# Reordering the first normalisation and the S5 power squarings in a hybrid decoder step

## What was changed

It reorders work and moves some waits; no operation is added, and one that loads the root table writes another column of a scratch tile.

- ScalarE: the six squares of group 1 go ahead of the eight of group 0, the root of group 1 ahead of the sine and cosine, and the root and the copied spread of group 0 come two k-blocks earlier.
- VectorE: the sum of group 1's squares goes ahead of the first add of group 0, all three adds of group 0 go ahead of the split of x, and the reciprocal of group 0 comes after three k-blocks where it came after five.
- TensorE: in the pairs of `u`, the small products that sum the squares or spread the root sit behind other k-blocks.
- GpSimd: the low half of unit 6 comes after `s5_squarings(1)`, where it came before it, and `s5_squarings(2)` comes before the low half of unit 7.

```diff
--- before.py
+++ after.py
@@ -650,7 +650,7 @@
 
         dve = nc.vector
         if i == 0:
-            dve.wait_ge(pq_done, KD)
+            dve.wait_ge(pq_done, SECOND_BY_ACT + KD)
         else:
             dve.wait_ge(x0_add, i)
         if i < 2:
@@ -670,13 +670,13 @@
     def x_second_sum_dve():
 
         dve, pairs = nc.vector, GT[:, 0:768].rearrange("p (k c) -> p k c", c=384)
-        dve.wait_ge(pq_done, KD + 4)
+        dve.wait_ge(pq_done, 4)
         dve.tensor_tensor(SQ[:, 0:2], SQ[:, 0:2], SQ[:, 2:4], ALU.add).then_inc(pq_used, 1)
         dve.wait_ge(s_xc[1], 128)
         dve.tensor_tensor(pairs, X0[:, 6:8, 384:768], X0[:, 6:8, 384:768], ALU.mult).then_inc(pq_used, 1)
         dve.wait_ge(pq_used, 2)
         dve.tensor_tensor(SQ[:, 0:2], SQ[:, 0:2], pairs, ALU.add).then_inc(pq_used, 1)
-        dve.wait_ge(pq_done, KD + SECOND_BY_ACT)
+        dve.wait_ge(pq_done, SECOND_BY_ACT)
         dve.wait_ge(pq_used, 3)
         dve.tensor_tensor(SQ[:, 0:2], SQ[:, 0:2], HF0[:], ALU.add).then_inc(pq_used, 1)
         dve.wait_ge(pq_used, 4)
@@ -1566,7 +1566,6 @@
         s5_rows()
         s5_squarings(0)
         gate_lows_counted()
-        split_apart(6)
         s5_squarings(1)
         u = 6
         while u < FFN + 2:
@@ -1585,8 +1584,9 @@
                 u += 1
                 continue
             if u == 6:
+                split_apart(6)
+                s5_squarings(2)
                 split_apart(7)
-                s5_squarings(2)
                 split_begun(8, TILE_END[6])
                 s5_squarings(3)
                 split_ended(8)
@@ -1815,9 +1815,9 @@
 
         pe.wait_ge(s_par, 16)
         u_pair(0, 0)
-        u_pair(2, 0, {6: lambda: x_sums_pe(1), 7: lambda: x_spread_pe(1)})
-        u_pair(0, 1, {2: lambda: x_sums_pe(0), 6: lambda: x_spread_pe(0)})
-        u_pair(2, 1, {3: lambda: x_sums_pe(2), 4: lambda: x_spread_pe(2), 5: lambda: bias_by_distance(0),
+        u_pair(2, 0, {4: lambda: x_sums_pe(1), 6: lambda: x_spread_pe(1)})
+        u_pair(0, 1, {0: lambda: x_sums_pe(0), 3: lambda: x_spread_pe(0)})
+        u_pair(2, 1, {3: lambda: x_sums_pe(2), 4: lambda: bias_by_distance(0), 5: lambda: x_spread_pe(2),
                       6: lambda: bias_by_distance(1)})
         u_pair(0, 2)
         u_pair(2, 2)
@@ -2457,18 +2457,18 @@
             x_plain_high_act(k)
         high_weights(2)
         high_weights(3)
+        x_squares_act(1, range(SECOND_BY_ACT))
         x_first_squares_act(range(KD))
-        x_squares_act(1, range(SECOND_BY_ACT))
+        x_root_act(1)
         act.wait_ge(red_ok, 1)
         nc.scalar.activation(SF("sin"), SF("r"), ACT.Sin)
         nc.scalar.activation(SF("cos"), SF("r2"), ACT.Sin).then_inc(sin_ok, 1)
-        nc.scalar.activation(SF("unused_root")[:, 1:2], ZERO[:], ACT.Sqrt)
-        x_root_act(1)
+        nc.scalar.activation(SF("unused_root")[:, 0:1], ZERO[:], ACT.Sqrt)
         for k in range(KD):
             x_split_act(k, k + 1)
-            if k == 3:
+            if k == 1:
                 x_root_act(0)
-            if k == 7:
+            if k == 5:
                 x_root_copy_act()
             x_squares_act(2, [k])
         evict_u(0, 1)
@@ -3018,15 +3018,14 @@
             tt(high_low(u)[1], WXR[:, u - 2, :], high_low(u)[0].bitcast(F32), ALU.subtract).then_inc(half_ok, 1)
         dve.wait_ge(den_ok, 1)
         nc.vector.reciprocal(SF("den"), SF("den")).then_inc(den_inv, 1)
+        x_second_sum_dve()
         x_first_add_dve(0)
-        x_second_sum_dve()
         x_recip_dve(1)
         x_first_add_dve(1)
-        x_split_dve(0, 2)
         x_first_add_dve(2)
-        x_split_dve(2, 5)
+        x_split_dve(0, 3)
         x_recip_dve(0)
-        x_split_dve(5, 8)
+        x_split_dve(3, 8)
         x_third_sum_dve()
         for j in range(2):
             evict_first_u_dve(j)
@@ -3062,6 +3061,7 @@
         combine(W_re, pdr, b_re, pdi, b_im, ALU.subtract)
         combine(W_im, pdr, b_im, pdi, b_re, ALU.add)
         dve.sem_inc(w_ok, 1)
+
         do(nc.vector.memset(HST[:], 0.0))
         dve.wait_ge(rows_ok, 2)
         combine(OFF_re, c_re, par, nc_im, pai, ALU.add)
```

## The computation

```python
def rmsnorm(x, w):
    xf = x.astype(jnp.float32)
    y = xf * lax.rsqrt(jnp.mean(xf * xf, axis=-1, keepdims=True) + EPS)
    return (y * w.astype(jnp.float32)).astype(x.dtype)
...
    h = rmsnorm(x, norm1_w)
    proj = h @ w_in          # columns: z, xBC, dt, u, q, k, v, 3 x 1024 gate columns
...
# s5_mixer(u = proj[..., OFF_U:OFF_Q], ...)
    lam = lax.complex(lam_re.astype(jnp.float32), lam_im.astype(jnp.float32))
    step = jnp.exp(log_dt.astype(jnp.float32))[:, None]
    a_bar = jnp.exp(lam * step)
    b_bar = ((a_bar - 1.0) / lam)[:, :, None] * lax.complex(b_re.astype(jnp.float32), b_im.astype(jnp.float32))
...
    a_cum, h = lax.associative_scan(lin_combine, (a_seq, bu), axis=1)
```

## Baseline

| | |
|---|---|
| median of 3 runs | 1687.9 us (1686.29 to 1688.27) |
| profiled execution, its own time | 1687.9 us |
| span of the profile | 1686.2 us |
| granted TensorE clock, mean | 0.996 |
| TensorE (PE) busy | 1651.7 us, 98% |
| VectorE (DVE) busy | 976.0 us, 58% |
| GpSimd (POOL) busy | 786.2 us, 47% |
| ScalarE (ACT) busy | 558.7 us, 33% |

### Its profile

One profiled execution on the slowest core, in us unless ns is written; L12 is line 12 of the kernel. 1 busy time (PEld: TensorE's weight loads), 2 busy tenths in 40 slices (PEclk: granted clock), 3 DMA queues, 4 the chain that ended last, 5 costly groups with the idle time before them and its releaser, 6 DMA issues. The chain is left out here.

```text
span 1686.2 us, 30852 instructions
## 1 busy us (share of the span) xinstructions
PE 1651.7 (98%) x12229; PEld 1600.4 (95%) x12229; DVE 976.0 (58%) x1649; ACT 558.7 (33%) x1247; POOL 786.2 (47%) x748
## 2 busy tenths in 40 slices
PE   7999999999999999999999999999999999999997
PEld 6999999999999998889899999999999999999997
DVE  6879811406535554777782289666665555744346
ACT  6432121342213332443420154343443333322233
POOL 5382122222321111141422325777777777787774
PEclk9999999999999999999999999999999999999998
DMA  5364462332233235434465531443433344966443
GB/s 208 83 128 136 112 201 88 92 89 91 87 93 102 89 130 149 145 123 131 137 206 191 163 114 51 169 162 145 152 141 141 141 167 167 362 227 268 162 185 103
DMA packets 96332, 245.85 MB, mean 146 GB/s; under 512 B 14384, under 2 KB 42800, under 8 KB 95944
## 3 DMA queue, kind: packets, MB, share of 16 engines
q1 hardware_dynamic: 74352, 174.48, 30.3%
q0 software_dynamic: 10256, 33.59, 6.7%
q10 hardware_dynamic: 11592, 35.96, 6.3%
HBM read 177.11 MB, written 66.65 MB: 145 GB/s over the span
## 5 line engine op out<-in xcount | busy, mean ns | idle before, releaser
L1686 PE MATMUL ps<-HL,WH 128*128 128x384 f32 (+1 forms) x1536 | 508.1, 331 | 14.0 <-DVE WL L2979 6.9
L1687 PE MATMUL ps<-HH,WL 128*128 128x384 f32 (+1 forms) x1536 | 497.3, 324 | 0.0
L1688 PE MATMUL ps<-HH,WH 128*128 128x384 f32 (+1 forms) x1536 | 496.3, 323 | 0.0
L1686 PEld LDWEIGHTS ps<-HL,WH 128*128 128x128 f32 x1536 | 289.4, 188 | 26.7 <-issue 17.2
L1687 PEld LDWEIGHTS ps<-HH,WL 128*128 128x128 f32 x1536 | 289.6, 189 | 0.3
L1688 PEld LDWEIGHTS ps<-HH,WH 128*128 128x128 f32 x1536 | 289.6, 189 | 0.0
L1344 POOL TENSOR_TENSOR WL<-WRAW,WH 128x1024 fp32r<-128x1024 f32 x59 | 144.4, 2448 | 240.8 <-DMA WH<-in_w 240.8
L1341 POOL DMA_DIRECT2D WH<-in_w x59 | 34.5, 585 | 359.9 <-PE ps L1688 358.4
L2979 DVE TENSOR_TENSOR X<-X,ps 128x528 f32<-128x528 f32 (+2 forms) x170 | 107.9, 656 | 155.3 <-PE ps L2279 104.4
L2979 DVE TENSOR_TENSOR RB<-RB,ps 128x528 f32<-128x528 f32 x60 | 42.1, 701 | 103.6 <-ACT RB L2894 86.0
L2368 ACT ACTIVATE GT<-ps 128x384 f32<-128x384 f32 (+1 forms) x72 | 33.2, 464 | 204.3 <-PE ps L1688 181.5
(11 more groups left out here) (468 smaller groups left out, 4267.0 us busy)
## 6 DMA issues: line engine op xcount, KB each, us to landing
WRAW<-in_w SPq DMA_DIRECT2D x74, 512.0 KB, 3.4
ffn_scratch<-STG SPq DMA_DIRECT2D x70, 528.0 KB, 3.2
WH<-in_w POOLq DMA_DIRECT2D x62, 512.0 KB, 4.6
SOP<-ffn_scratch SPq DMA_DIRECT2D x36, 528.0 KB, 8.0
gate_scratch<-GT ACTq DMA_DIRECT2D x24, 528.0 KB, 3.0
PX<-gate_scratch ACTq DMA_DIRECT2D x22, 528.0 KB, 4.3
HL<-ffn_scratch SPq DMA_DIRECT2D x22, 528.0 KB, 10.9
RAWB<-in_w SPq DMA_DIRECT2D x10, 1024.0 KB, 6.7
```

The source lines that it names most:

```text
L1686: nc.tensor.matmul(out, wh, rl, start=start, stop=False)
L1687: nc.tensor.matmul(out, wl, rh, start=False, stop=False)
L1688: return nc.tensor.matmul(out, wh, rh, start=False, stop=stop)
```

## A guess before measuring

The prediction took TensorE, at 98%, to set the pace: 1687.9 us less 1.5 for the norm plus 4.2 for unit 6's wait gives 1690.6 us, range 1684.8 to 1693.5, chances 0.22 faster, 0.43 within 0.2%, 0.35 slower.

## Measured

Run time went up by 0.61%.

| | before | after |
|---|---|---|
| median of 8 runs | 1688.09 us (1686.29 to 1689.78) | 1697.71 us (1693.83 to 1700.96) |
| ratio, 95% interval | | 1.0061 (1.005 to 1.0073) |
| profiled execution, its own time | 1687.9 us | 1695.86 us |
| span of the profile | 1686.2 us | 1694.2 us |
| mean granted TensorE clock of it | 0.996 | 0.992 |

The change costs 9.6 us by the medians; the two profiled spans differ by 8.0 us. The 13 spans of the changed kernel have a mean granted clock between 0.989 and 0.994, and the longer ones have the lower clock.

The account below looks back on a forecast made before the run.

Parts of the forecast that it names:

- the turn-taking and its end time: GpSimd's small operations pass one per 2.3 us VectorE operation, last to about 100 or 101 us; unit 6's subtraction to about 103.
- the length of the wait: TensorE's wait for unit 6's low half, needed near 97.8 us: some 4 us (3 to 5.5), 4.2 us in the sum.
- the discount: At unit 6, ready and needed times both shift with the gain, so the wait was put at some 4 us.
- no term for the clock: At unit 6's low half, the sum held only the wait, 4.2 us, and nothing for a lower TensorE clock.
- the gain of the norm: First projection: VectorE's denser splitting wins back 1.5 us of the 3.8 us TensorE waits for low halves of x.
- group 1's squares would not start sooner: ScalarE at the head: the last pieces of x land near 18 us; these squares began at 18.34 us before anyway.
- TensorE would wait 2 us for the sums: First projection: sums come only some 0.4 us sooner but are asked for two k-steps earlier, so TensorE waits about 2 us.

## Review

### Why the prediction was wrong

**Main cause.** The loss comes from the place of 24 small GpSimd operations (128x16) ahead of the low half of weight unit 6. Most of them run while VectorE does 128x2048 operations of 2.3 us, and the two engines take turns: nine small operations took 17.52 us. The low half was ready at 103.84 us, TensorE had been free for it from 97.56 us, waited 6.33 us, and then worked at half clock, which cost another 2.6 us in the profiled execution. The kernel went from 1688.09 to 1697.71 us, ratio 1.0061 (1.005 to 1.0073). With GpSimd's order alone changed it took 1693.18 us against 1687.74 (1.0039, 1.0023 to 1.0054); with the norm alone reordered 1688.83 against 1687.74 (not told apart); with the small operations in the same order but put into GpSimd's idle time, on the old norm, 1688.7 against 1687.83 (1.0005, 0.9995 to 1.0015).

**Right: the turn-taking and its end time.** The prediction read from the profile of before that small GpSimd operations pass one per VectorE operation, and put the end of unit 6's low half near 103 us; it ended at 103.84 us. The reason for one per operation is told by the Trainium skill, page "SBUF — State Buffer", section "SBUF: two separate sides": VectorE, when both inputs are in SBUF, and GpSimd, when it reads SBUF, hold a pair of ports as an exclusive lock for the whole instruction. The trace agrees: 17.52 us for nine operations here, 2.66 us for nine when they ran beside VectorE's operations of about 0.5 us. Nor is it the length of VectorE's operation alone: in the kernel after, nine went by in 2.00 us beside a memset of 3.47 us, which reads nothing.

```profile
102.31 3.47 DVE L3077 MEMSET KTS<- 128x4096 f32 x1 [0.92 <-DVE FINS L2979]
103.80 2.00 POOL L1369 TENSOR_TENSOR SP<-SP 128x16 f32<-128x16 f32 x9
```

**Wrong: the length of the wait.** The prediction said some 4 us, 3 to 5.5, and put 4.2 us into its sum, from 103 us ready and 97.8 us needed. Those two times are 5.2 us apart. That both would shift with the gain does not shorten the distance between them, so the discount had no ground. Measured were 6.33 us, with the low half 0.8 us later than said and TensorE ready for it 0.2 us sooner.

**Wrong: no term for the clock.** The prediction priced a TensorE wait at its own length. In the profiled execution the granted clock fell to its lower level about 1.9 us into the wait and stayed there for 5.8 us of work behind it: 18 matmuls about 0.32 us apart that go 0.174 us apart at full clock, 18 x 0.146 = 2.6 us. With TensorE kept busy through the same stretch by useless products the clock stayed at 1.00 and the kernel took 1692.53 us, about 5 us less than with the wait, though unit 6 began 2.1 us later. This is the largest of the three misses in the profiled execution: without its 2.6 us that execution would be at 1693.3 us, just inside the stated end of 1693.5 us. The median of 1697.71 us lies further out, and no single term explains it. The Trainium skill, page "TensorE: Matmul & The Clock Gate", section "What's actually happening", has the array's clock set by how busy TensorE has recently been, between 1.2 and 2.4 GHz; the trace agrees for this wait, 0.50 behind it and 1.00 with the wait filled, but not everywhere: with only GpSimd's order changed the clock was 0.51 in a stretch in which TensorE was busy throughout, and there the measurement decides.

**Wrong: the gain of the norm.** The prediction gave the reordered norm 1.5 us. It was right that group 1's squares would not start sooner (18.21 us after, 18.34 before, since x lands then) and that TensorE would wait 2 us for the sums (2.12 us). TensorE did finish the first pair of group 1 about 0.5 us sooner (41.57 instead of 42.08 us), and it was still 0.5 us ahead when it took up group 2 (53.08 instead of 53.60 us). What was missed is that this gain is given back there. TensorE catches up with VectorE, which forms the halves of group 2. The small products that spread the root of group 2 were moved one k-block back, and VectorE's split of group 2 starts when they are done; first the rows before, then after:

```profile
48.98 0.94 DVE L763 SCALAR_TENSOR_TENSOR HF<-X,PRM,ps 128x288 f32<-128x288 f32 x2 [0.47 <-PE ps L727]
...
58.54 0.45 DVE L748 TENSOR_TENSOR HL<-HF,HH 128x288 fp32r<-128x288 f32 x1
```

```profile
50.25 0.94 DVE L763 SCALAR_TENSOR_TENSOR HF<-X,PRM,ps 128x288 f32<-128x288 f32 x2 [2.25 <-PE ps L727]
...
58.37 0.48 DVE L748 TENSOR_TENSOR HL<-HF,HH 128x288 fp32r<-128x288 f32 x1
...
58.90 0.40 PE L1686 MATMUL ps<-HL,WH 128*128 128x288 f32 x1
```

VectorE starts 1.27 us later and begins its last low half of the group only 0.17 us earlier. TensorE takes that half up at 58.90 us, right after it is written, and starts the second gate at 78.64 us instead of 78.78 us: 0.14 us of gain is left. That the moved products hold VectorE back is read from these rows; no run moved them alone. With only the norm changed the kernel took 1688.83 us against 1687.74 us (1.0008, 0.9998 to 1.0019), which shows neither the 1.5 us of gain nor a loss.

**The sum as measured**, for the profiled execution: 6.33 us of wait, 2.6 us at half clock, less 0.84 us of a later wait of TensorE, for a copy by ScalarE into the tile STT, that shrank (1.08 to 0.24 us), less 0.14 us: 8.0 us, the difference of the spans. A VectorE operation that starts at 157.83 us before starts at 165.97 us after, 8.1 us later, so the loss lies ahead of it. Behind it, 1.9 us of a wait near 1060 us fell away (2.4 to 0.5 us), and a stretch there at the lower clock, which the kernel before did not have in its profile, took nearly as much. The medians differ by 9.6 us. The mean granted clock of the changed kernel's executions was 0.990, that of before 0.994 to 0.995 in the batches beside the experiments, while the profiled execution of the changed kernel had 0.992, so the remaining 1.6 us fit further time at half clock. This is not shown: no execution of the changed kernel over 1696 us was profiled.

### What to carry to other kernels

Before putting small GpSimd operations ahead of something that TensorE needs, look at what VectorE does in that stretch: beside VectorE operations of 2.3 us that read two tiles of SBUF, count about one small operation for each of them (nine took 17.52 us here). A TensorE wait of 6.3 us in this kernel, which is 98% TensorE, cost more than its length, so leave room in an estimate for a stretch at half clock behind such a wait. When a reorder shortens an early wait, follow the next chain that TensorE depends on to its end, since the gain can be lost where TensorE catches up with the engine that feeds it.

### What the runs showed of the hardware

The clock also fell where TensorE did not pause. With only GpSimd's order changed, the lower level began at about 90.3 us, in a run of 128x32 products without a gap between them, and the stretch from 90.3 to 97.1 us has TensorE busy 6.80 of 6.80 us at a clock of 0.51:

```profile
89.93 0.39 PE L1832 MATMUL ps<-CDG,W_im 128*128 128x32 f32 x2
90.15 0.39 PE L1832 MATMUL ps<-CDG,W_re 128*128 128x32 f32 x2
90.38 0.54 PE L1832 MATMUL ps<-CDG,W_im 128*128 128x32 f32 x2
90.73 0.61 PE L1832 MATMUL ps<-CDG,W_re 128*128 128x32 f32 x2
```

The same products in the profiles of before and after ran at full clock, so this comes in some executions only. It fits the scatter of single runs of one kernel: 22 runs of the kernel before on one chip took 1684.4 to 1691.55 us, the shortest with a mean granted clock of 0.997 and the longest with 0.992. What starts such a stretch stays open.
